# A sixth ring slot and a contiguous feature order for the expert weights of a two-block transformer

**Profiler page.** One profiled execution on the slowest core, in us unless ns is written; L12 is line 12 of the kernel. 1 busy time (PEld: TensorE's weight loads), 2 busy tenths in 40 slices (PEclk: granted clock), 3 DMA queues, 4 the chain that ended last, 5 costly groups with the idle time before them and its releaser, 6 DMA issues.

```text
span 2390.0 us, 30782 instructions
## 1 busy us (share of the span) xinstructions
PE 2129.0 (89%) x13094; PEld 1835.5 (77%) x13094; DVE 1592.3 (67%) x1307; ACT 981.7 (41%) x1072; POOL 709.9 (30%) x353
## 2 busy tenths in 40 slices
PE   7997978998999897899898869899898877999897
PEld 6896967998999896899796748677677566777675
DVE  5898436999899575799834565555464346555655
ACT  4433455334433454433333334434442334443443
POOL 2899101996899000499600000000000000000000
PEclk9998988999999897999899879999998788999998
DMA  9786614786786561678652036787884104867865
GB/s 331 261 271 211 203 54 152 263 273 229 256 272 225 160 182 45 228 259 274 205 156 99 1 140 235 278 298 253 287 283 156 36 9 167 288 241 284 304 241 190
DMA packets 281912, 495.95 MB, mean 208 GB/s; under 512 B 11816, under 2 KB 167576, under 8 KB 281616
## 3 DMA queue, kind: packets, MB, share of 16 engines
q1 hardware_dynamic: 257952, 410.20, 50.9%
q0 software_dynamic: 23552, 82.75, 10.1%
q10 hardware_dynamic: 272, 1.05, 0.1%
HBM read 486.57 MB, written 12.10 MB: 209 GB/s over the span
## 4 chain that ended last, share of the span: by engine, by line
PE 75%; DVE 12%; DMA 6%; ACT 4%; issue 2%; DVEq 0%; ACTq 0%; SPq 0%
PE psum L936 73%; DVE low L1933 3%; DVE nrm L1933 2%; DMA ring<-in_moe_w_up 2%; ACT wh L1585 2%; DMA ring<-in_ffn_w_up 2%; DMA ring<-in_moe_w_down 1%; PE psum L996 1%; DVE hl L1933 1%; PE psum L1152 1%; DMA ring<-in_moe_w_gate 1%; DVE hh L2062 1%; DVE xl L1933 0%; DVE aux L1933 0%; DVE nrm L1999 0%
## 5 line engine op out<-in xcount | busy, mean ns | idle before, releaser
L1933 DVE TENSOR_TENSOR low<-ring,wh 128x2048 fp32r<-128x2048 f32 (+2 forms) x338 | 969.6, 2892 | 417.4 <-ACT wh L1585 417.2
L1585 ACT ACTIVATE wh<-ring 128x2048 fp32r<-128x2048 f32 (+2 forms) x338 | 641.7, 1905 | 707.8 <-PE psum L936 279.2
L936 PE MATMUL psum<-xh,wh 128*128 128x256 f32 x1832 | 519.6, 284 | 7.9 <-DVE xl L1933 4.1
L936 PE MATMUL psum<-xl,wh 128*128 128x256 f32 x1832 | 518.9, 283 | 0.0
L936 PE MATMUL psum<-xh,low 128*128 128x256 f32 x1832 | 516.6, 282 | 0.0
L726 POOL TENSOR_TENSOR big<-big 128x1024 f32<-128x1024 f32 x144 | 376.6, 2615 | 11.3
L936 PEld LDWEIGHTS psum<-xh,wh 128*128 128x128 f32 x1832 | 351.0, 192 | 13.4 <-issue 7.4
L936 PEld LDWEIGHTS psum<-xl,wh 128*128 128x128 f32 x1832 | 349.1, 191 | 1.5
L936 PEld LDWEIGHTS psum<-xh,low 128*128 128x128 f32 x1832 | 349.5, 191 | 0.0
L936 PE MATMUL psum<-wh,xh 128*128 128x256 f32 (+5 forms) x864 | 277.8, 322 | 12.6 <-DVEq L629 5.9
L936 PE MATMUL psum<-wh,xl 128*128 128x256 f32 (+5 forms) x864 | 276.5, 320 | 0.0
(11 more groups left out here) (330 smaller groups left out, 2488.5 us busy)
## 6 DMA issues: line engine op xcount, KB each, us to landing
ring<-in_moe_w_gate SPq DMA_DIRECT2D x64, 1024.0 KB, 5.5
ring<-in_moe_w_up SPq DMA_DIRECT2D x64, 1024.0 KB, 5.6
ring<-in_moe_w_down SPq DMA_DIRECT2D x64, 1024.0 KB, 5.9
big<-in_ada_w POOLq DMA_DIRECT2D x48, 1024.0 KB, 8.0
ring<-in_ffn_w_gate SPq DMA_DIRECT2D x44, 1024.0 KB, 5.5
ring<-in_ffn_w_up SPq DMA_DIRECT2D x44, 1024.0 KB, 5.6
ring<-in_ffn_w_down SPq DMA_DIRECT2D x44, 1024.0 KB, 6.3
ring<-in_mlstm_w_in SPq DMA_DIRECT2D x16, 1024.0 KB, 5.6
```

The lines of the kernel that those rows point to most:

```text
L936: return pe.matmul(out_, lhsT, rhs, start=start, stop=stop, **kw)
L1585: act.activation(wh[n % PARTS][:, 0:w], ring[n % RING][:, 0:w], ACT.Copy).then_inc(high, 1)
L1933: return dve.tensor_tensor(out_, a, b, op)
```

**Timings so far.**

| what | value |
|---|---|
| median of the timed runs | 2391.02 us |
| the profiled execution's own time, its span | 2391.78 us, 2390.0 us |
| granted TensorE clock, mean over the span | 0.929 |
| TensorE busy, share of the span | 2129.0 us, 89% |
| VectorE, ScalarE busy | 1592.3 us (67%), 981.7 us (41%) |
| chain of waits: TensorE, VectorE, DMA, ScalarE | 75%, 12%, 6%, 4% |
| loads of expert gate, up and down pieces | 64 each, 1024 KB, 5.5, 5.6 and 5.9 us from issue to landing |

**Task.**

```python
def grouped_moe(h, router_w, router_b, w_gate, w_up, w_down):
    xf = h.reshape(T, D)                                  # 256 x 1024
    aff = jax.nn.sigmoid((xf @ router_w).astype(jnp.float32))
    ...                                                   # group of a token, two experts in it, weights w
    def expert_block(args):
        xb, e = args
        hid = jax.nn.silu(xb @ w_gate[e]) * (xb @ w_up[e])   # 1024 -> 512
        return hid @ w_down[e]                               # 512 -> 1024
    ys = lax.map(expert_block, (xs, blk_expert)).reshape(P, D)
    out = jnp.zeros((T, D), ys.dtype).at[tok_buf].add(ys * w_buf[:, None].astype(ys.dtype))
    return out.reshape(B, S, D).astype(h.dtype)
```

**Modification.** The expert stages use six slots; the sixth lies in a part of the tile `big` that is free there, and the small window's one-hot matrix moves to the tile `PT` to make room. The slot of a piece is now looked up in a table (the least recently used one) and no longer n modulo 5. A partition now takes consecutive rows of the expert weights, so one piece is a run of 8 KB for each partition, where it was four runs of 2 KB (gate, up) or two of 4 KB (down). Feature f thereby sits in another partition and block, so the rows to be gathered are written in the new order by ScalarE and VectorE, the gated product is read out of PSUM with a stride, and the small window's matmuls pick their weight columns with a stride.

```diff
+        ring.append(nc.alloc_sbuf_tensor_at("ring5", [P, SLOT], F32, offset=big_addr + 4 * 5120))
+        low.append(nc.alloc_sbuf_tensor_at("low5", [P, SLOT], F32R, offset=big_addr + 4 * 5120))
+        onehot_small = nc.alloc_sbuf_tensor_at("onehot_small", [P, TT, P], F32R, offset=PT_addr)
...
             if which == "d":
-                return md[layer].rearrange("e (h s p) n -> h e p s n", p=P, s=2, h=2)[half][expert]
+                return md[layer].rearrange("e (p h s) n -> h e p s n", p=P, s=2, h=2)[half][expert]
             w = {"g": mg, "u": mu}[which]
-            return w[layer].rearrange("e (h k p) n -> h e p k n", p=P, h=2)[half][expert]
+            return w[layer].rearrange("e (p h k) n -> h e p k n", p=P, h=2)[half][expert]
...
+        SLOT_OF, PREVIOUS, USES = [], [], []
+        for kind, _, more in stream:
+            slots = RING + 1 if kind == "moe" else RING
+            for _ in range(6 * E if kind == "moe" else 3 * more if kind == "ffn" else 1):
+                last = [max((n for n, at in enumerate(SLOT_OF) if at == i), default=-1) for i in range(slots)]
+                i = last.index(min(last))
+                PREVIOUS.append(last[i])
+                SLOT_OF.append(i)
+                USES.append(SLOT_OF.count(i))
...
             def load(n, src, shape):
-                if n >= RING:
-                    sp.wait_ge(piece_used, n - RING + 1)
-                sp.dma_start(slot(n, shape), src).then_inc(loaded[n % RING], 16)
+                if USES[n] > 1:
+                    sp.wait_ge(piece_used, PREVIOUS[n] + 1)
+                sp.dma_start(slot(n, shape), src).then_inc(loaded[SLOT_OF[n]], 16)
...
-        onehot = bigr[:, 6144:6144 + 2 * SLOTS_ALL].rearrange("p (t w j) -> p t w j", t=TT, j=P)
+        onehot = bigr[:, 7168:7168 + 8 * P].rearrange("p (t w j) -> p t w j", t=TT, j=P)
+        def seats_of(t, first, width):
+
+            if first == 4:
+                return onehot_small[:, t, :]
+            return onehot[:, t, first:first + width, :].rearrange("p w j -> p (w j)")
...
+        def by_chunk(ap):
+
+            if ap.shape[1] == 2 * P:
+                return ap.rearrange("p (q s) -> p s q", s=2)
+            return ap.rearrange("p (q c) -> p c q", c=4)
+
+        def in_chunks(ap):
+
+            if ap.shape[1] == 2 * P:
+                return ap.rearrange("p (s q) -> p s q", s=2)
+            return ap.rearrange("p (c q) -> p c q", c=4)
...
                                             last = mm(psum[seats, banks[0], 0:256], x4[:, kt, seats],
-                                                      slot(n, GUM)[:, i, 256 * c:256 * (c + 1)], kt == 0, kt == KT - 1)
+                                                      slot(n, GUM)[:, i, :].rearrange("p (q h s) -> p h q s", h=2, s=2)
+                                                      [:, c], kt == 0, kt == KT - 1)
...
-                        act.activation(hT[w == 1][:, :, :].rearrange("p f t -> p (f t)")[:, 0:n],
-                                       psum[:, GA[w == 1], 0:n], ACT.Silu).then_inc(moe_gated, 1)
+                        act.activation(in_chunks(hT[w == 1][:, :, :].rearrange("p f t -> p (f t)")[:, 0:n]),
+                                       by_chunk(psum[:, GA[w == 1], 0:n]), ACT.Silu).then_inc(moe_gated, 1)
...
-                    act.activation(rows_h[:, t, :], nrm[:, t, :], ACT.Copy).then_inc(rows_high, 1)
+                    act.activation(rows_h[:, t, :].rearrange("p (k q) -> p k q", k=KT),
+                                   nrm[:, t, :].rearrange("p (q k) -> p k q", k=KT), ACT.Copy).then_inc(rows_high, 1)
...
-                        h = hT[w == 1][:, :, :].rearrange("p f t -> p (f t)")[:, 0:n]
+                        h = in_chunks(hT[w == 1][:, :, :].rearrange("p f t -> p (f t)")[:, 0:n])
                         dve.wait_ge(moe_gated, b0 + block_of(q, w) + 1)
-                        dve.scalar_tensor_tensor(out=h, in0=h, scalar=weight[:, i:i + 1], in1=psum[:, UA[w == 1], 0:n],
+                        dve.scalar_tensor_tensor(out=h, in0=h, scalar=weight[:, i:i + 1],
+                                                 in1=by_chunk(psum[:, UA[w == 1], 0:n]),
                                                  op0=ALU.mult, op1=ALU.mult).then_inc(moe_hidden, 1)
...
-                    tt(rows_l[:, t, :], nrm[:, t, :], rows_h[:, t, :].bitcast(F32), ALU.subtract)\
+                    tt(rows_l[:, t, :].rearrange("p (k q) -> p k q", k=KT),
+                       nrm[:, t, :].rearrange("p (q k) -> p k q", k=KT),
+                       rows_h[:, t, :].bitcast(F32).rearrange("p (k q) -> p k q", k=KT), ALU.subtract)\
                         .then_inc(rows_low, 1)
```

More of the change, by code:

```diff
@@ L182, in build @@
         hl = [sb(f"hl{i}", [P, 2, T], F32R) for i in range(2)]
+        PT_addr = -(-nc.sbuf_base // 32) * 32
         PT = [sb(f"PT{i}", [P, W3]) for i in range(2)]
@@ L205, in build @@
         onerow = nc.dram_tensor("bias_row", (3, H, W3), F32, kind="Internal").ap()
-        loaded = [sem(f"slot{i}_loaded") for i in range(RING)]
+        loaded = [sem(f"slot{i}_loaded") for i in range(RING + 1)]
         piece_used = sem("piece_used")
@@ L285, in slot @@
             k, w = shape
-            return ring[n % RING][:, 0:k * w].rearrange("p (k w) -> p k w", k=k)
+            return ring[SLOT_OF[n]][:, 0:k * w].rearrange("p (k w) -> p k w", k=k)
         def linear_slots(w, widths):
@@ L326, in parts @@
             k, w = shape
-            return [b[:, 0:k * w].rearrange("p (k w) -> p k w", k=k) for b in (wh[n % PARTS], low[n % RING])]
+            return [b[:, 0:k * w].rearrange("p (k w) -> p k w", k=k) for b in (wh[n % PARTS], low[SLOT_OF[n]])]
         def slot_count(n):
-            return 16 * (n // RING + 1)
+            return 16 * USES[n]
         def chunk_piece(n0, which, c, chunks):
@@ L938, in piece_in @@
             def piece_in(n):
-                pe.wait_ge(loaded[n % RING], slot_count(n))
+                pe.wait_ge(loaded[SLOT_OF[n]], slot_count(n))
             def used(last, n):
@@ L1388, in gather @@
                                 last = mm(psum[:, bank, i * w:(i + 1) * w], rows[:, t, kt * P:(kt + 1) * P],
-                                          onehot[:, t, first:first + width, :].rearrange("p w j -> p (w j)"),
-                                          t == 0 and rows is rows_h, t == TT - 1 and rows is rows_l)
+                                          seats_of(t, first, width), t == 0 and rows is rows_h, t == TT - 1 and rows is rows_l)
                     last.then_inc(gathered, 1)
@@ L1396, in weights_of_slots @@
                     for t in range(TT):
-                        last = mm(psum[:, 5, 16 + 4 * w:20 + 4 * w], onehot[:, t, w, :].bitcast(F32),
+                        last = mm(psum[:, 5, 16 + 4 * w:20 + 4 * w], seats_of(t, w, 1).bitcast(F32),
                                   route[:, R_LOC + 4 * t:R_LOC + 4 * t + 4], t == 0, t == TT - 1)
@@ L1507, in turn_slots @@
                             last = pe.transpose(psum[:, at // 512, at % 512:at % 512 + P],
-                                                onehot[:, t, w, :].bitcast(F32), ident)
+                                                seats_of(t, w, 1).bitcast(F32), ident)
                     last.then_inc(slots_turned, 1)
@@ L1579, in high_part @@
             def high_part(n, shape):
-                act.wait_ge(loaded[n % RING], slot_count(n))
+                act.wait_ge(loaded[SLOT_OF[n]], slot_count(n))
                 if n >= PARTS:
@@ L1584, in high_part @@
                 w = shape[0] * shape[1]
-                act.activation(wh[n % PARTS][:, 0:w], ring[n % RING][:, 0:w], ACT.Copy).then_inc(high, 1)
+                act.activation(wh[n % PARTS][:, 0:w], ring[SLOT_OF[n]][:, 0:w], ACT.Copy).then_inc(high, 1)
             def root_mean(ss, n, halved=False):
@@ L2026, in low_part @@
                 w = shape[0] * shape[1]
-                tt(low[n % RING][:, 0:w], ring[n % RING][:, 0:w], wh[n % PARTS][:, 0:w].bitcast(F32), ALU.subtract)\
+                tt(low[SLOT_OF[n]][:, 0:w], ring[SLOT_OF[n]][:, 0:w], wh[n % PARTS][:, 0:w].bitcast(F32), ALU.subtract)\
                     .then_inc(split, 1)
@@ L2597, in place_slots @@
                         .then_inc(slots_set, 1)
-                    tt(onehot[:, t, 4].rearrange("p (h j) -> p h j", h=2), spread(iota[:, 0:HALF], 1, 2),
+                    tt(seats_of(t, 4, 1).rearrange("p (h j) -> p h j", h=2), spread(iota[:, 0:HALF], 1, 2),
                        spread(spread(seats[:, t, 4], 1, HALF), 1, 2), ALU.is_equal).then_inc(slots_set, 1)
```

**Outcome.** New time over old: 0.9759, so faster.

The kernel takes 2331.93 us (median of four runs, 2322.55 to 2336.41) against 2388.96 us before (four runs, 2377.92 to 2392.62). The ratio is 0.9759 with a 95% interval of 0.9734 to 0.9783: faster by 2.4%, about 57 us.

What follows compares the result with a forecast made beforehand. TensorE was taken to bound the expert stages. Two stages, each with 15 us fewer waits and 6 us less matmul time, gave 42 us and so 2349 us, in a range of 2322 to 2384.

Steps and rivals of the forecast that it cites:

- main mechanism: Expert stages: a sixth slot starts each load one piece earlier, reducing TensorE's waits, at most about 25 us a stage.
- sum, 42 us: Two expert stages, each with 15 us fewer waits and 6 us less matmul time: 42 us.
- The waits that could be had: TensorE's waits in each expert stage: 15 of 25.2 us counted, since transfer itself limits during the short window.
- The clock: Expert stages: granted clock 0.91 after stalls, 1.00 without; fewer stalls save another 6 us of matmul time a stage.
- The length of a piece: Full window: 12 matmuls at 414 ns make 5 us of lead, more than the longest wait, 4.2 us.
- A reading: Expert stages: TensorE is the limit, busy 46 to 50 us of every 50 us stretch.
- The strides: Gated product and router: ScalarE and VectorE use strides; the gate's activation half as much again costs 5 us, mostly hidden.
- The strongest way to a slower kernel: Small window's matmuls read weight pairs; doubling their 28.5 us a stage would give about 2406 us; 0.07 for slower.
- The longer runs: Expert weight loads: should help the landing a little, but nothing priced them, so they added nothing.

**Why the prediction was right in its direction and low in its size.**

**The main cause.** The time fell by about 57 us because the sixth slot lets each expert load start one piece earlier, and that is enough for nearly every load to be split before TensorE needs it. With the sixth slot alone, on the old feature order with its runs of 2 and 4 KB, the kernel took 2330.93 us against 2389 us before; the longer runs alone, with five slots, gave 2376.95 us; with the longer runs and four slots it took 2499.17 us. The forecast was 2349 us in a range of 2322 to 2384 us, faster, and 2331.93 us was measured. Its main mechanism, an earlier issue that takes waits off TensorE, was right. Its sum, 42 us, was too small, mostly because it left ten of the 25 us of waits in place, and its reason why one piece of lead is enough was wrong.

**How one piece of lead removes a wait.** Two late loads of the first expert stage show it. The timeline before, around one of them, a piece of a down matrix that TensorE needs right after the gate and up pieces of a small window (start us, us, engine, line, operation, and in brackets the idle time and what ended it):

```profile
1582.89 2.70 SPq L646 DMA_DIRECT2D ring<-in_moe_w_down  x2
...
1589.32 1.91 ACT L1585 ACTIVATE wh<-ring 128x2048 fp32r<-128x2048 f32 x1 [5.39 <-DMA ring<-in_moe_w_down]
...
1591.27 2.29 DVE L1933 TENSOR_TENSOR low<-ring,wh 128x2048 fp32r<-128x2048 f32 x1 [5.48 <-ACT wh L1585]
...
1593.61 0.80 PE L936 MATMUL psum<-wh,hh 128*128 128x512 f32 x1 [3.26 <-DVE low L1933]
```

The load is issued when TensorE has released the slot, at 1582.89 us; landing, high part and low part take until 1593.6 us, 10.7 us. In between TensorE has only the short gate and up pieces of the small window to do and then stands still for 3.26 us. The same place after the change:

```profile
1578.24 3.12 SPq L660 DMA_DIRECT2D ring<-in_moe_w_down  x2
...
1584.14 1.91 ACT L1618 ACTIVATE wh<-ring 128x2048 fp32r<-128x2048 f32 x1 [2.07 <-DMA ring<-in_moe_w_down]
...
1586.08 2.29 DVE L1967 TENSOR_TENSOR low<-ring,wh 128x2048 fp32r<-128x2048 f32 x1 [2.16 <-ACT wh L1618]
...
1588.76 0.51 PE L969 MATMUL psum<-wh,hh 128*128 128x512 f32 x1
```

TensorE ends its last full piece before the small window at 1581.00 us here, so the load is issued 2.8 us ahead of that point, where it was issued on it. It also lands in 5.9 us instead of 6.4. Together that is the wait. The trip from issue to low part hardly changed (10.7 us, now 10.1); what grew is the work that TensorE has in hand meanwhile, from 7.5 to 10.5 us. The low part is written 0.4 us before TensorE turns to it, so the sixth slot is only just enough here. Another late load before the change is an up piece issued at 1535.07 us that lands 7.2 us later. TensorE does not wait for this piece itself: VectorE has to write its low part before it turns to the remainders (the low parts of the hidden features), and TensorE stands still for 4.0 us behind those. After the change that load is issued 1.9 us before the corresponding point and lands in 5.3 us, and 0.1 us of the stall is left.

**The waits that could be had (counted 15 of 25.2 us a stage).** This step failed: it held that in the small window the transfer itself limits, so that ten of the 25 us would stay. Nearly all of it went. From the first expert matmul of the stage to its last product, the windows of before and after are (duration, then busy us of TensorE first, clock after the engines):

```profile
1422.32:1778.45 356.13, 334.58 (x1593) 259.90 (x1593) 205.94 (x133) 155.73 (x117) 0.00 (x0) 0.96 0.76 267
1778.45:1795.49 17.04, 14.45 (x83) 10.11 (x84) 10.40 (x11) 8.28 (x8) 0.00 (x0) 1.00 1.03 349
```

```profile
1427.86:1758.83 330.97, 330.87 (x1619) 256.84 (x1620) 209.16 (x136) 158.14 (x118) 0.00 (x0) 1.00 0.79 295
1758.83:1768.21 9.38, 8.25 (x56) 5.30 (x55) 6.58 (x8) 5.67 (x6) 0.00 (x0) 1.00 0.90 289
```

TensorE's idle time in the two rows of each kernel goes from 24.1 to 1.2 us (373.17 - 349.03 and 340.35 - 339.12), 22.9 us less. In the second stage it goes from 23.7 to 0.5 us. Half of the step was sound: while TensorE works through the four short gate and up pieces of a small window, DMA is full, before the change and after it (the same columns, then DMA share and GB/s):

```profile
1583.23:1590.36 7.13, 7.12 (x65) 4.50 (x64) 1.82 (x2) 1.63 (x2) 0.00 (x0) 1.00 1.02 379
```

```profile
1581.36:1588.83 7.47, 7.47 (x66) 4.57 (x65) 4.38 (x4) 4.69 (x4) 0.00 (x0) 1.00 1.00 396
```

What did not follow is that the waits stay. The sixth slot lets a load begin ahead of this stretch, while TensorE is still at a full window, and over the whole stage DMA had room (share 0.76 and 0.79 in the rows above). The Trainium skill, "Perfetto Trace Analysis", section Optimization Strategy, says that the same gap repeating on the engine that should be saturated can mean too few buffers for the next tile; the trace agrees, with waits of 2.2 to 4.2 us that came back six times in the first stage and went with one more slot.

**The clock (counted 6 us a stage).** The mechanism was right, and the term was somewhat small. Over the same rows TensorE's busy time for the same work falls from 349.0 to 339.1 us, 9.9 us, and in the second stage from 338.4 to 331.3 us, 7.2 us; the granted clock goes from 0.96 to 1.00 in the long rows of the first stage. Behind the wait that ended at 1593.61 us the granted clock stood at 0.50, the 1.2 GHz level, from 1594 to 1598 us:

```profile
1594.00:1596.00 2.00, 2.00 (x6) 1.52 (x6) 2.00 (x1) 0.30 (x1) 0.00 (x0) 0.50 1.05 410
1596.00:1598.00 2.00, 2.00 (x6) 1.57 (x5) 0.44 (x2) 1.61 (x1) 0.00 (x0) 0.50 1.05 388
```

The 24 matmuls after the wait took 8.59 us, where another run of 24 in the kernel after the change, from 1541.28 us on, took 5.57 us at 1.00. The Trainium skill, "TensorE: Matmul & The Clock Gate", Part 1, tells of these two levels and that activity releases the throttle; the rows agree, with the clock back at 1.00 by 1600 us.

**The sum, as measured.** The first stage became 32.8 us shorter (22.9 of idle, 9.9 of busy time) and the second 30.3 us, 63 us in all; the forecast had 2 x (15 + 6) = 42. The two profiled executions differ by 55.4 us. The one after reached the result of the first router at 1414.4 us and the one before at 1408.8; the other three kernels, two of which have the new feature order, reached it at 1405.6 to 1409.3 us, so these 5.6 us are not the change's. Another 2.2 us were lost between the two stages (209.3 us, where it was 207.1), and no run separates what they are made of.

**The length of a piece.** This step failed too: the forecast took 12 matmuls at 414 ns, 5 us, and so a lead longer than the longest wait. The 414 ns are the time of one matmul in a pipeline: 72 of them follow each other in 16.69 us, so a piece takes 2.8 us. The lead of one piece is therefore shorter than the longest wait of 4.2 us. It sufficed because the late loads also landed sooner (6.4 to 5.9 us and 7.2 to 5.3 us in the two followed above), which the forecast had not counted on; that the waits went was luck as far as this step goes. Why these loads landed sooner is not shown; over all loads of the stages the medians rose.

**A reading.** The forecast had TensorE busy 46 to 50 us of every 50 us stretch. Between 1500 and 1550 us of the kernel before it is 43.8 us. The sum goes by the waits and not by this share, so nothing hangs on it.

**The strides.** The strongest way to a slower kernel was that the small window's weight columns, two out of every four, would double the time of its matmuls. They went from 381 to 389 ns each, from 28.5 to 29.9 us a stage. The gate's activation reads PSUM with a stride and went from 591 to 592 ns, the product with the up part from 744 to 745 ns. What grew was the router's copy of rows, outside the expert stage, where ScalarE and VectorE read every eighth float32 (`biasr` and `tailr` are the tiles that take the copy and VectorE's subtraction; the first two lines are before the change, the others after it):

```profile
L1933 DVE TENSOR_TENSOR tailr<-nrm,biasr 128x1024 fp32r<-128x1024 f32 x2 | 2.4, 1222 | 1.2 <-ACT biasr L1894 1.2
L1894 ACT ACTIVATE biasr<-nrm 128x1024 fp32r<-128x1024 f32 x2 | 2.0, 1050 | 0.8 <-DVEq L629 0.8
```

```profile
L1927 ACT ACTIVATE biasr<-nrm 128x1024 fp32r<-128x1024 f32 x2 | 4.0, 2067 | 0.8 <-DVEq L643 0.8
L1967 DVE TENSOR_TENSOR tailr<-nrm,biasr 128x1024 fp32r<-128x1024 f32 x2 | 4.0, 2024 | 2.3 <-ACT biasr L1927 2.3
```

With the sixth slot on the old feature order the three operations take 381, 1049 and 1225 ns, so it is the new order that made them longer. The copy and the subtraction now stand on the chain of waits, but the way from the transposed rows to the router's first comparisons grew only from about 7.0 to 7.3 us, because TensorE's router matmuls had filled it before. The Trainium skill, "SBUF — State Buffer", section Door 1: The DMA port swizzle, says that consecutive accesses to the same 16-byte line of SBUF run at full bandwidth, with two or more needed per line, and that each access that crosses to a new line pays a penalty; both cases agree, the pairs out of four (389 against 381 ns) and the every eighth (2067 against 1050 ns).

**The longer runs (counted as nothing).** Beside the sixth slot they show no gain (2331.93 us with them, 2330.93 us without). With five slots the kernel with the longer runs and the new order was 0.4% faster than the one before, 12 us. Whether the runs gain a little beside the sixth slot that the strides take back, 1.4 us a stage in the small window's matmuls alone, is too small for these runs to show.

**What to carry to other kernels.**

Size a ring by the trip and not by the mean rate: from the release of a slot to the moment its next piece can be used there are the landing and every conversion on the way (10.7 and 10.1 us for the load followed above), and the consumer must have that much work in the other slots at its fastest stretch, which here is where pieces are short (7.5 us with five slots, 10.5 us with six). A stage whose DMA is at 0.76 on average can still hold stretches where DMA is full. Read the length of a piece from the distance of instructions in the chain and not from their durations, which overlap on TensorE. Where TensorE on the path starts to wait, its clock can add to the price of the wait: here 22.9 us less idle time in the first stage came with 9.9 us less busy time for the same work.

**What the runs showed of the hardware.**

A read of SBUF at every eighth float32 cost ScalarE 2067 ns where the plain one took 1050, and VectorE 2024 ns where it took 1222, both on 128x1024 elements; a read of PSUM at every fourth float32, on 128x512 elements, took 592 and 745 ns where the plain one took 591 and 744. Runs of 8 KB instead of 2 and 4 KB cut the packets of the first expert stage from 47744 to 19188, and the median landing of a 1 MB load changed by 0.4 us at most while five slots were in use. With the longer runs these medians were 5.0 to 5.1 us with four slots, 5.3 to 5.6 us with five and 5.6 to 6.3 us with six: with each slot more a load landed later, and the fastest of the three kernels is the one whose loads take longest. The Trainium skill, "DMA: Bandwidth & Descriptors", section Specifications, puts the least transfer for line rate at 512 B; that the step from 2 KB to 8 KB brought so little agrees with it.
